# A hybrid attention and mixture-of-experts step: four jobs of TensorE, ScalarE, VectorE and GpSimd put in another order

### Which function is being tuned?

```python
def ec_moe(x, router_w, w1, w3, w2):
    """Expert-choice routing over the routed set = all tokens of x. x: (b, T, D)."""
    b, T, D = x.shape
    N = b * T
    xf = x.reshape(N, D)
    probs = jax.nn.softmax(jnp.matmul(xf.astype(jnp.float32), router_w.astype(jnp.float32)), axis=-1)
    cap = EC_CAPACITY_FACTOR * N // N_EXPERTS
    gates, idx = lax.top_k(probs.T, cap)
    xe = xf[idx]
    h = jax.nn.silu(jnp.einsum('ecd,edf->ecf', xe, w1)) * jnp.einsum('ecd,edf->ecf', xe, w3)
    ye = jnp.einsum('ecf,efd->ecd', h, w2) * gates[..., None].astype(x.dtype)
    out = jnp.zeros_like(xf).at[idx.reshape(-1)].add(ye.reshape(-1, D))
    return out.reshape(b, T, D)

def trunk_layer(x, mod, ...):
    shift1, scale1, gate1, shift2, scale2, gate2 = jnp.split(mod[:, None, :].astype(x.dtype), 6, axis=-1)
    h = rmsnorm(x, norm1_w) * (1.0 + scale1) + shift1
    p = jnp.matmul(h, w_in)
...
    x = x + gate1 * jnp.matmul(jnp.concatenate([o, s], axis=-1), w_out)
    h2 = rmsnorm(x, norm2_w) * (1.0 + scale2) + shift2
    x = x + gate2 * ec_moe(h2, router_w, w1, w3, w2)
    return x, s_f, s_b
```

### What does the change do?

Four places change, and with them the PSUM banks of a few jobs.

- `sum_rows(8)` goes ahead of the first tile of the projection `u`, not behind it.
- ScalarE's table load for Sqrt goes ahead of `mix_store(ST)`, the two copies of the prompt's turned mix.
- At the end of the trunk all of `ada_product(11)` stands ahead of the turn of the sample's indices. `gate2_product(0)` moves into the first expert's products, `route_sum(ST)` ahead of the wait for the gathered rows, and of two spare products one is left, in the bank of `XS`. On VectorE `sample_rows` moves behind the first two steps of the prompt's softmax.
- On GpSimd both halves of the prompt's residual add stand ahead of the gather; before, the second half's add stood behind it.

```diff
@@ -111,8 +111,8 @@
     names += [("aS",), ("aP",)] + [("zS", h) for h in range(HEADS)] + [("zP",)]
     names += [("v", t) for t in range(TILES)]
     names += [("g", t) for t in range(TILES)] + [("sum", 6)]
-    names += [("kd", 0), ("kd", 1), ("sum", 7)] + [("kd", t) for t in range(2, TILES)] + [("ds", n) for n in range(CHUNKS)]
-    names += [("u", 0), ("sum", 8)] + [("g1", qd) for qd in range(4)] + [("u", t) for t in range(1, TILES)]
+    names += [("kd", 0), ("kd", 1), ("sum", 7)] + [("kd", t) for t in range(2, TILES)] + [("ds", n) for n in range(CHUNKS)] + [("sum", 8)]
+    names += [("u", 0)] + [("g1", qd) for qd in range(4)] + [("u", t) for t in range(1, TILES)]
     names += [(name, t) for t in range(2) for name in ("attF", "attB")]
     names += [("sv", 0), ("sum", 9), ("sv", 1), ("mix", 0), ("o", 0)] + [(name, t - i) for t in range(2, TILES) for i, name in enumerate(("sv", "mix"))]
     names += [("bias_two",), ("mT", 0, 0), ("mT", 0, 1)]
@@ -132,9 +132,9 @@
         if t >= 3:
             names += [("lgT", t - 3)]
     names += [("adaR", 10), ("hT", ST - 1, 0), ("hT", ST - 1, 1), ("logit", ST - 2), ("lgT", ST - 1), ("logit", ST - 1)]
-    names += [("mT", ST, 0), ("mT", ST, 1), ("pS",), ("out", ST, 0), ("out", ST, 1), ("adaR", 11), ("slotsS",), ("g2", 0)]
-    names += [("hT", ST, 0), ("hT", ST, 1), ("lgT", ST), ("XS", 0), ("XS", 1), ("logit", ST)]
-    names += [("pP",), ("slots",), ("g2", 1), ("XP",)]
+    names += [("mT", ST, 0), ("mT", ST, 1), ("pS",), ("out", ST, 0), ("out", ST, 1), ("adaR", 11), ("slotsS",)]
+    names += [("hT", ST, 0), ("hT", ST, 1), ("lgT", ST), ("logit", ST), ("XS", 0), ("XS", 1)]
+    names += [("pP",), ("g2", 0), ("slots",), ("g2", 1), ("XP",)]
     numbers, in_bank, turn = {}, [0] * BANKS, 4
     for name in names:
         bank = FRONT.get(name, PLACED.get(name))
@@ -680,19 +680,21 @@
                     double_diagonal(t + 3)
             wait_filled(pool, JOB["o", ST])
             nc.gpsimd.memset(xe[:, :, SLOTS:PADDED], 0.0).then_inc(xe_zeroed, 1)
-            cols = [slice(half * 512, (half + 1) * 512) for half in range(2)]
             for half in range(2):
+                cols = slice(half * 512, (half + 1) * 512)
                 wait_stored(pool, JOB["out", ST, half])
-                nc.gpsimd.tensor_tensor(out_tmp[:, half, :], out_tmp[:, half, :], gate1_rows[:, 1, cols[half]], ALU.mult).then_inc(residual_step, 1)
+                nc.gpsimd.tensor_tensor(out_tmp[:, half, :], out_tmp[:, half, :], gate1_rows[:, 1, cols], ALU.mult).then_inc(residual_step, 1)
+                pool.wait_ge(residual_step, 2 * half + 1)
+                ins = nc.gpsimd.tensor_tensor(x[:, ST, cols], x[:, ST, cols], out_tmp[:, half, :], ALU.add)
                 if half == 0:
-                    pool.wait_ge(residual_step, 1)
-                    nc.gpsimd.tensor_tensor(x[:, ST, cols[0]], x[:, ST, cols[0]], out_tmp[:, 0, :], ALU.add).then_inc(residual_step, 1)
+                    ins.then_inc(residual_step, 1)
+                else:
+                    pool.wait_ge(residual_step, 2)
+                    ins.then_inc(x1_ready, 1)
             pool.wait_ge(xn2_saved, 16 * ST)
             wait_stored(pool, JOB["slotsS",])
             pool.indirect_dma_start(out=xe_rows[0:CAP_S, :], out_offset=None, in_=xn2_dram[0:SAMPLE, :],
                                     in_offset=bass.IndirectOffsetOnAxis(ap=slot_first_s[0:CAP_S, 0:1], axis=0)).then_inc(gathered, 16)
-            pool.wait_ge(residual_step, 3)
-            nc.gpsimd.tensor_tensor(x[:, ST, cols[1]], x[:, ST, cols[1]], out_tmp[:, 1, :], ALU.add).then_inc(x1_ready, 1)
             save_rows(ST)
             pool.dma_start(final_w, final_norm_w.rearrange("(a n) -> a n", a=1).to_broadcast([P, D])).then_inc(final_loaded, 16)
             pool.wait_ge(xn2_saved, 16 * TILES)
@@ -975,8 +977,8 @@
                         filled(nc.tensor.matmul(bank(n), ones.to_broadcast([P, P]), gate1_sums[:, w, half * 512:(half + 1) * 512],
                                                 start=True, stop=True), n)
 
+            sum_rows(8)
             project("u", COL_U, [0])
-            sum_rows(8)
             gate1_products()
             project("u", COL_U, range(1, TILES))
             pe.wait_ge(qe_ready, 1)
@@ -1116,17 +1118,15 @@
             filled(mm, n)
             mix_out(ST, 0)
             mix_out(ST, 1)
-            ada_product(11, range(0, 1))
+            ada_product(11)
             pe.wait_ge(top_rows_ready, 1)
             n = JOB["slotsS",]
             wait_bank_free(pe, n)
             filled(nc.tensor.transpose(bank(n)[:, 0:EXPERTS], top_rows[:, 0, :], ident[0:EXPERTS, 0:EXPERTS]), n)
-            ada_product(11, range(1, 2))
-            gate2_product(0)
-            spare_products("lgT", (ST,), 1)
             route_turn(ST)
-            spare_products("lgT", (ST,), 1)
             route_parts(ST)
+            route_sum(ST)
+            spare_products("XS", (0,), 1)
             pe.wait_ge(gathered, 16)
             for half in range(2):
                 n = JOB["XS", half]
@@ -1136,7 +1136,6 @@
                     mm = nc.tensor.transpose(bank(n)[:, j * CAP_S:(j + 1) * CAP_S], by_row(xe_rows[0:CAP_S, :])[:, kt, :],
                                              ident[0:CAP_S, 0:CAP_S])
                 filled(mm, n)
-            route_sum(ST)
             pe.wait_ge(xe_zeroed, 1)
             wait_stored(pe, JOB["XS", 0])
 
@@ -1208,7 +1207,8 @@
                 if not first:
                     pe.wait_ge(xe_ready, expert)
                 if first:
-                    behind = {(0, 0, 0): prompt_probs, (0, 1, 0): all_slots, (0, 1, 1): lambda: gate2_product(1), (1, 1, 0): prompt_rows}
+                    behind = {(0, 0, 0): prompt_probs, (0, 0, 1): lambda: gate2_product(0), (0, 1, 0): all_slots,
+                              (0, 1, 1): lambda: gate2_product(1), (1, 1, 0): prompt_rows}
                     for k2 in range(2):
                         for which in range(2):
                             w = up_chunk(which, k2)
@@ -1453,8 +1453,8 @@
             nc.scalar.activation(stats[:, 157:158], x1_scale[:, 0:1], ACT.Exp)
             act.wait_ge(max_ready, 1)
             nc.scalar.activation(logits[:, 0:ST], logits[:, 0:ST], ACT.Exp).then_inc(exp_ready, 1)
+            nc.scalar.activation(stats[:, 126:127], x1_scale[:, 0:1], ACT.Sqrt)
             mix_store(ST)
-            nc.scalar.activation(stats[:, 126:127], x1_scale[:, 0:1], ACT.Sqrt)
 
             def gate2_rows(half):
 
@@ -1856,13 +1856,15 @@
                 if t < TILES:
                     x1_mean(t - 2)
 
-            def softmax(lo, hi):
+            def softmax(lo, hi, meanwhile=None):
 
                 n = hi - lo
                 part = logits[:, lo:hi]
                 top = stats[:, 112 + lo:112 + hi]
                 link(nc.vector.tensor_reduce(top, part, AX_X, ALU.max))
                 nc.vector.tensor_tensor(part, part, top[:, :, None].to_broadcast([P, n, EXPERTS]), ALU.subtract).then_inc(max_ready, 1)
+                if meanwhile is not None:
+                    meanwhile()
                 dve.wait_ge(exp_ready, 1 if lo == 0 else 2)
                 total = stats[:, 120 + lo:120 + hi]
                 link(nc.vector.tensor_reduce(total, part, AX_X, ALU.add))
@@ -1933,10 +1935,9 @@
             store_route(ST)
             x1_mean(ST)
             store_logit_parts(ST)
-            sample_rows()
             store_logits(ST)
             wait_stored(dve, JOB["logit", ST])
-            softmax(ST, TILES)
+            softmax(ST, TILES, sample_rows)
             for r in range(rounds_s, rounds_s + rounds_p):
                 top_round(work_p, r, "pP" if r == rounds_s else None, last=(r == rounds_s + rounds_p - 1))
             for i in (0, 4):
```

More of the change, by code:

```diff
@@ L102 @@
 PLACED = {("adaR", 10): 6, ("mT", ST, 0): 7, ("mT", ST, 1): 3, ("pS",): 2, ("out", ST, 0): 0, ("out", ST, 1): 1, ("adaR", 11): 3,
-          ("slotsS",): 7, ("g2", 0): 7, ("hT", ST, 0): 5, ("hT", ST, 1): 6, ("lgT", ST): 4, ("XS", 0): 3, ("XS", 1): 6, ("logit", ST): 5,
-          ("pP",): 5, ("slots",): 5, ("g2", 1): 7, ("XP",): 6}
+          ("slotsS",): 7, ("hT", ST, 0): 5, ("hT", ST, 1): 6, ("lgT", ST): 4, ("logit", ST): 5, ("XS", 0): 4, ("XS", 1): 7, ("pP",): 6,
+          ("g2", 0): 4, ("slots",): 5, ("g2", 1): 7, ("XP",): 6}
 def job_numbers():
```

### Where does the old version spend its time?

One profiled execution on the slowest core, in us unless ns is written; L12 is line 12 of the kernel. 1 busy time (PEld: TensorE's weight loads), 2 busy tenths in 40 slices (PEclk: granted clock), 3 DMA queues, 4 the chain that ended last, 5 costly groups with the idle time before them and its releaser, 6 DMA issues.

```text
span 1350.5 us, 23959 instructions
## 1 busy us (share of the span) xinstructions
PE 1328.7 (98%) x10662; PEld 469.9 (35%) x10662; DVE 444.3 (33%) x795; ACT 167.0 (12%) x271; POOL 107.6 (8%) x112
## 2 busy tenths in 40 slices
PE   8999999998999999999999999999999999999996
PEld 3544545554333333333333333333333333333331
DVE  3189876646221303032121213031221212130315
ACT  3443514222300000000000000000000000000002
POOL 0300000111200001010100000010101000000000
PEclk8999999999999999999999999999999999999998
DMA  9633630118699999999999999999999999999994
GB/s 327 235 125 135 247 122 29 76 70 335 256 427 417 424 418 427 420 414 431 415 428 418 426 421 425 420 427 420 415 429 416 426 419 424 420 421 420 425 399 186
DMA packets 62032, 470.60 MB, mean 348 GB/s; under 512 B 5479, under 2 KB 15540, under 8 KB 37422
## 3 DMA queue, kind: packets, MB, share of 16 engines
q1 hardware_dynamic: 55104, 451.56, 80.8%
q0 software_dynamic: 6080, 18.18, 4.5%
q10 hardware_dynamic: 814, 0.37, 0.1%
HBM read 456.72 MB, written 13.37 MB: 348 GB/s over the span
## 4 chain that ended last, share of the span: by engine, by line
PE 95%; DVE 2%; DMA 1%; issue 0%; ACT 0%; SPq 0%; POOLq 0%; POOL 0%; DVEq 0%; ACTq 0%
PE psum L1174 49%; PE psum L1190 16%; PE psum L773 10%; PE psum L1201 8%; PE psum L1021 4%; PE psum L815 2%; DMA ring<-in_ada_w_dram 1%; PE psum L742 1%; PE psum L860 1%; DVE both L1880 0%; DVE both L1879 0%; PE psum L955 0%; PE psum L950 0%; PE psum L1035 0%; DVE both L1884 0%
## 5 line engine op out<-in xcount | busy, mean ns | idle before, releaser
L1174 PE MATMUL psum<-ring,both 128*32 128x512 f32 x6144 | 664.0, 592 | 0.4 <-issue 0.3
L1174 PEld LDWEIGHTS psum<-ring,both 128*32 128x32 f32 x6144 | 199.4, 110 | 458.1 <-issue 456.8
L2019 DVE TENSOR_TENSOR both<-both,psum 128x512 f32<-128x512 f32 x48 | 50.5, 1052 | 556.2 <-PE psum L1174 556.2
L1190 PE MATMUL psum<-ring,both 128*32 128x512 f32 x2048 | 231.4, 592 | 0.0
L1501 ACT ACTIVATE both<-psum 128x512 f32<-128x512 f32 x48 | 28.7, 597 | 930.0 <-PE psum L1174 930.0
L773 PE MATMUL psum<-ring,feat 128*128 128x512 f32 x320 | 139.1, 593 | 0.0
L1190 PEld LDWEIGHTS psum<-ring,both 128*32 128x32 f32 x2048 | 66.6, 110 | 153.2 <-issue 153.2
L1201 PE MATMUL psum<-ring,both 128*32 128x512 f32 x1024 | 118.7, 592 | 0.0
L671 POOL DMA_INDIRECT both<-xn_dram,both x45 | 49.4, 1098 | 583.7 <-DVE both L2030 574.3
L773 PEld LDWEIGHTS psum<-ring,feat 128*128 128x128 f32 x320 | 60.2, 190 | 74.0 <-issue 73.8
L2049 DVE SCALAR_TENSOR_TENSOR both<-psum,both 64x512 f32<-64x512 f32 x32 | 24.0, 749 | 181.3 <-PE psum L1201 181.0
(11 more groups left out here) (284 smaller groups left out, 580.3 us busy)
## 6 DMA issues: line engine op xcount, KB each, us to landing
ring<-in_exp_w_dram SPq DMA_DIRECT2D x192, 2048.0 KB, 14.5
ring<-in_ada_w_dram SPq DMA_DIRECT2D x8, 2048.0 KB, 7.8
ring<-in_ada_w_dram SPq DMA_DIRECT2D x8, 1024.0 KB, 12.1
ring<-in_w_in_dram SPq DMA_DIRECT2D x4, 2048.0 KB, 15.4
ring<-in_w_out_dram SPq DMA_DIRECT2D x2, 2048.0 KB, 13.4
acc_dram<-x POOLq DMA_DIRECT2D x5, 512.0 KB, 3.0
xn_dram<-feat POOLq DMA_DIRECT2D x5, 512.0 KB, 2.9
x<-acc_dram SPq DMA_DIRECT2D x5, 512.0 KB, 16.4
```

The lines of the kernel that those rows point to most:

```text
L1174: mm = nc.tensor.matmul(role_bank(role)[f4 * PART:(f4 + 1) * PART, :], xe[:, kt, part * PART:(part + 1) * PART], w[:, kt % 2, f4 * 512:(f4 ...
L1190: mm = nc.tensor.matmul(role_bank("Y_A")[at:at + PART, :], h[:, c, part * PART:(part + 1) * PART], w[:, f, half * 512:(half + 1) * 512], s ...
L2019: role_stored(nc.vector.tensor_tensor(h_rows[:, part, :].rearrange("p (c a) -> p a c", a=PART), silu_h[:, part % 2, :].rearrange("p (a c) ...
```

### How long did it take before?

| what | us |
|---|---|
| time, median of 3 runs (lowest to highest) | 1353.85 (1352.37 to 1354.03) |
| the profiled execution: time, its span in the trace | 1352.37, 1350.5 |
| TensorE busy, matmuls (98% of the span) | 1328.7 |
| VectorE busy (33%) | 444.3 |
| ScalarE busy (12%) | 167.0 |
| GpSimd busy (8%) | 107.6 |

### What was expected?

The prediction took TensorE to bound the kernel where the change acts. It summed 1353.85 + 5.05 (sum's wait) + 1.5 (tail) = 1360.4 us, and for a possible clock fall put the likeliest case at 1360.6, range 1358.0 to 1364.0.

### Did it help?

New time over old: 1.0099, so slower.

The changed kernel takes 1367.30 us (median of 4 runs, 1365.38 to 1367.87), before it was 1353.87 us (4 runs). The ratio is 1.0099, 95% interval 1.0082 to 1.0116: 13.4 us slower. The profiled execution took 1367.65 us, with a span of 1365.8.

A forecast was written before the change was run, and what follows sets the result against it.

The forecast's parts named there:

- The sum's wait: At sum_rows(8), ahead of u's first tile: TensorE idles about 5.05 us for VectorE's sixteenth step, nothing behind recovers it; +5.05.
- The case put against it: VectorE's sums end before TensorE asks, the gather lands as early as before, one spare product less: about 1352.9 us.
- The clock: Behind the sum's new idle stretch: a fall of TensorE's clock could add some us; likeliest 1360.6 instead of 1360.4.
- The table load: Before the prompt's output products: copies held about 1.5 us; with ada_product(11)'s 1.0, uses up 2.13 us slack, indices 0.4 later.
- The end of the trunk: From indices to first expert: gathered rows 0.5 us ahead, against gate2_product(0) lengthening the first expert by 2.0; tail nets +1.5.

### Why was the forecast wrong?

The main cause, in two halves of nearly one size. The new order makes TensorE wait and moves work to where it costs: 6 to 7 us. And behind the waits its clock is at half at up to three places, which costs 6.5 to 7 us more. The forecast had the first half (6.55 us) and put 0.2 us at the second. What separates them is a run of the changed kernel with its idle stretches filled by unused products: it took 1360.83 us, 6.9 over the kernel before, where the changed kernel took 1367.30 (ratios to the kernel before 1.0041, 1.0027 to 1.0056, and 1.0099, 1.0082 to 1.0116, so the two are apart by more than their intervals). In the filled kernel the clock was 1.00 throughout those places. The unused products aren't quite free: with them the gathered rows were turned 6.24 us behind the indices, and 5.59 in the kernel with the sum alone put back, where the clock was at 1.00 up to there as well. By this estimate some 0.65 us of the 6.9 are the filling's own cost, and the clock's share is between 6.5 and 7.1 us.

Point by point:

- **The sum's wait: right.** The forecast was that TensorE would idle 5.05 us because TensorE's sum over the partitions, now ahead of u's first tile, wants VectorE's sixteenth step, which ends that much behind the state products, and that nothing further on would take it back. The trace has 5.11 us, and the stretch from there to the turn of the probabilities is equal in both traces to 0.03 us (155.86 and 155.83). The case put against it, that VectorE's sums would be ready in time, didn't arise; its 1352.9 us doesn't follow from its own terms either (rows used 1.3 us earlier give 1352.55, and the 2.0 us of gate2 products that move into the first expert are left out of it).
- **The clock: the step that failed.** The forecast said that a fall of the clock behind this wait "could add some us", put 0.2 us of that into its number, and had it at no other place. With the sum alone moved the kernel took 6.7 us more, not 5.1: u's first tile went from 7.13 to 9.44 us at a granted clock of 0.50. In the changed kernel's profile the clock is at 0.50 in three stretches. Set against the filled kernel's profile, stretch by stretch: 2.11 us from the state products to u's second tile (22.94 against 20.83), 1.42 us from the turn of the probabilities to that of the indices (19.35 against 17.93), 3.34 us from there to the first expert's down products (58.62 against 55.28). Together 6.87 us.
- **The table load: its 1.3 to 1.5 us right, their price dependent on the rest.** The forecast was that ScalarE's table load would hold up the copies of the prompt's mix by about 1.5 us, which with 1.0 us of products moved ahead would use up TensorE's 2.1 us of slack at the sample's indices and bring these 0.4 us late. TensorE waited 1.28 us for the held-up copies. Moved alone the load changed nothing measurable (ratio 0.9992, 0.9983 to 1.0002), since TensorE had 2.1 us to spare at the indices. In the changed kernel the clock fell just behind this wait, the output products took 15.67 us and not 13.97, the slack was used up and TensorE came to the indices 1.9 us later, not the 0.4 forecast. In the filled kernel, at full clock, they came 0.46 us later, and that this meets the 0.4 is in part luck: TensorE still waited 0.22 us there, for a cast of VectorE that took 0.64 us and not 0.18 while GpSimd multiplied, which the forecast didn't have.
- **The end of the trunk: the order about right, the idle pieces overlooked.** The forecast weighed gathered rows used 0.5 us earlier, the later indices counted in, against 2.0 us of gate2 products moved into the first expert: +1.5. The rows were in fact used 0.4 us earlier in the kernel with the sum alone put back (195.19 us behind the state products, before 195.56). With the clock held, the filled kernel needed 0.5 us more up to the indices and 1.4 us more from there to the down products: 1.9, of which some 0.65 are the filling's. But work that had stood behind the indices (half of ada_product(11), the gate2 products, a spare product: 1.0, 2.0 and 0.7 us) had also kept TensorE busy between short waits. Without it TensorE waits 1.4, 0.9 and 0.5 us in a row there and then starts the first expert at half clock: 16 products in 3.64 us, before 1.92. Of the change, this end of the trunk alone cost 2.9 us by the medians (ratio 1.0018, 1.0008 to 1.0028), and 2.3 us by its profile from the state products on, of which 1.5 are those 16 products at half clock (3.37 us there).

The Trainium skill, page "TensorE: Matmul & The Clock Gate", section "What's actually happening", says that the clock's two states are 1.2 and 2.4 GHz and that activity, not idleness, is what holds the upper one. The rows agree: 0.50 and 1.00, and nothing but activity was added in the filled kernel. By that rule each wait had to be asked for its clock as well as for its length, which the forecast did for one of them, with a guess.

The places don't add up. By the medians, alone, the sum costs 0.46%, the table load nothing, the end of the trunk 0.18%; the last two together cost 0.28% (0.18 to 0.39), and all three 0.99% (0.82 to 1.16). The profiles say the same without the part ahead of the state products, whose length differs by up to 2.7 us between profiles whatever was changed: from the start of these products to the end it is 7.4 us more for the sum, 0.1 for the table load, 2.3 for the end of the trunk, 3.8 for the last two as a pair, 6.9 for the filled kernel and 13.7 for all three. That the pair costs more than its parts is shown by the traces: both live on the same 2.1 us of slack at the indices, of which 0.2 us are left in the pair's profile, and GpSimd's second add then ends behind the indices, so that TensorE waits 1.1 us for it, which it didn't with the end of the trunk changed alone. That all three cost another 0.25% over the sum and the pair is at the edge of what the intervals tell apart. The profiles have 2.5 us for it: set against the pair's, the changed kernel's is 1.4 us longer from the turn of the probabilities to that of the indices (19.35 against 17.93) and 1.5 us behind that (58.62 against 57.14). They show one thing that fits: the clock fell in the output products of the changed kernel and not in those of the pair, although the wait there was 1.28 us in both. Whether the sum's place makes that fall likelier, or it came by chance in one profile, stays open.

### What carries over to other kernels?

Where TensorE sets the time, count a new wait twice: its own length, and a stretch at half clock behind it, which here came to some 2 us behind a wait of 5.1 us and to 1.5 to 3.3 us behind a row of waits of 0.5 to 1.6 us. Work that has no hurry is worth most where TensorE would otherwise sit in short waits; taken out of such a place it costs its own time elsewhere and the clock as well. Slack at one wait can be spent once: add up all the parts of a change that draw on it before calling any of them free.

### What did the runs show of the hardware?

- The same wait doesn't always drop the clock. Ahead of the output products TensorE waited 1.28 us in three profiles, with the same jobs around it; the granted clock fell to 0.50 behind it in one (the changed kernel) and stayed at 1.00 in two (the table load alone, and the table load with the end of the trunk).
- A filler can cost as much as the fall that it prevents. Eleven spare products of 0.67 us in a wait of 5.1 us ran 2.2 us past its end and gave 1361.02 us, the empty wait 1360.76.
- A copy or a cast of VectorE can be held by an instruction of GpSimd. VectorE's copy of 16x64 elements takes 0.18 us, and took 1.10 us where GpSimd's residual add, started 0.2 us earlier, was under way; it ended 0.04 us behind the add.

```profile
347.43 1.26 POOL L688 TENSOR_TENSOR x<-x,both 128x512 f32<-128x512 f32 x1
347.63 1.10 DVE L1909 COPY both<-both 16x64 f32<-16x64 f32 x1
348.66 0.18 DVE L1910 COPY both<-both 16x64 f32<-16x64 f32 x1
```

The Trainium skill, page "SBUF — State Buffer", section "SBUF: two separate sides", describes this as an exclusive lock on a port pair that the two engines share, held for the whole of an instruction; the two ends agree with it. TensorE didn't wait for this copy. It did for a cast that was held in the same way in the kernel with the table load alone moved: it ended 0.05 us behind GpSimd's multiplication, where it takes 0.18 us in the kernel before.

```profile
335.61 1.26 POOL L686 TENSOR_TENSOR both<-both 128x512 f32<-128x512 f32 x1 [4.26 <-ACT both L1470]
336.29 0.63 DVE L1902 CAST both<-both 16x64 f32<-16x64 uint32 x1
336.97 0.23 PE L1123 MATMUL psum<-consts,both 16*128 16x16 f32 x1 [1.06 <-DVE both L1902]
```
